# Copies of weight blocks moved to another queue and stage, and banks, decay and exits of the pair units rearranged, in a kernel of three mixers

## The chip, the cores and the metric

One Trainium2 chip (trn2), one core of it. The metric is the device time of one execution, in microseconds; lower is better. The two kernels are compared as medians of runs on the same chip.

## The reference, cut to what matters

The input is x of 1024 rows by 1024 features, fp32. A first block of two layers, each a mixer and a squared-ReLU MLP, is followed by a second block with gated linear attention (GLA). Only the second block is touched in what it computes; the first one is where the weight blocks are prepared.

```python
def first_block(...):        # layer 0: windowed attention + memory attention, MLP
    ...                      # layer 1: LRU + memory attention, MLP; d_ff = 4096
def _layer(x, w_in, ...):    # second block
    h = x @ w_in
    q, k, v, gate_a, alpha_low, pool_in, gate_b, merge_logits = split(h)
    log_alpha = log_sigmoid(alpha_low @ w_alpha_up + b_alpha) / GATE_TAU
    G = cumsum(log_alpha)                       # within a chunk
    decay = exp(-abs(G[t] - G[s]))
    o = chunked attention of q, k, v with decay # 4 heads
    y_a = rms(o) * silu(gate_a)
    y_b = (trailing means of pool_in - pool_in) @ w_pool * silu(gate_b)   # 4 windows
    g_a, g_b = sigmoid(merge_logits + b_merge)
    y = (g_a * (y_a @ w_proj_a) + g_b * (y_b @ w_proj_b)) @ w_out
    return layernorm(alpha * x + y)
```

## The kernel before

Every fp32 product runs on TensorE (PE) as three products of fp32r halves: high by high, low by high, high by low. The engines' programs are written out by hand, one function for each engine, and meet in counted semaphores. Each engine works its program in order: a wait holds everything behind it on that engine, and DMA queues of SP and of POOL are worked in the order of issue in their programs.

The stages in order of time are: projections and attention of layer 0 , MLP 0, the LRU layer, MLP 1, then the pair units with GLA and pooling, the projections of the second block, and the layer norm. In the MLPs and pair units, a 2x2 block product is made with 7 products instead of 8, which need sums of weight blocks.

The weights of the second block are the array pair_blocks: 26 pair units (UNITS), each of 4 blocks of 256 KB in HBM. The sums that the 7 products need are in sum_blocks, of the same size. They are made by DMA alone: a copy of pair_blocks to sum_blocks (13 DMAs of two units, function copy_blocks), and then eight accumulating DMAs (add_blocks), which add blocks to blocks in place. Both are issued by POOL: the copies one at a time at odd h in the chunks of MLP 0 (L1138 to L1140), the additions behind each other at the beginning of the LRU layer (L1160), each one behind the one before it. SP reads the first sums in load_raw with n = 2, and waits there for all of them.

SP also issues the weight jobs (wraw), the exchanges of key and query rows that the rotary embedding needs (exchange, L802 and L803: rows are swapped between partitions), the operands of the MLPs (load_shared, L851), the raw blocks of the pair units (load_raw, L924) and the streamed half of their operand (load_streamed, L932).

In the key path of layer 0, the exchange of keys is followed by three operations of DVE (L3230 to L3232), then by four casts of ACT (L2329), and then ACT copies the V projection out of PSUM (L2178), which PE transposes (turned, L1497).

A pair unit has 7 products p1 to p7 with 4 parts each, 84 matmuls. Unit i writes three of four PSUM banks a, d and e (unit_banks). ACT copies four results per unit to a staging tile (pair_step, L2888) and DVE adds the rest (pair_exit, L3985 to L4001), and then scales rows with the norm (L3969, L3970). Even and odd units have different orders of products. Raw blocks become cell_hi by ACT (L2874) and cell_lo by POOL (L1200). Units 0 to 19 run between the parts of the four GLA heads, products of a unit at each phase. In a head, DVE makes the differences of G (difference, L3863), ACT makes exp of it (decay, L2761 on: two Exp of 512 columns a step, one each for the later and the earlier half, since the sign of the difference differs), and DVE multiplies q and k by it. Steps 1 to 7 are done this way, step 8 with one Exp.

Units 20 to 22 run beside pooling: pool_sums (L3790) makes the trailing mean of one half of a window group on DVE with a scan and four more operations, and PE multiplies with the pooling weights (L2036). In the program of DVE the exits of the next unit stand between the two pool_sums of a group. Units 22 to 25 hold the gates of branch b; there ya_low (L4029) makes the low half of y_a for the projection after.

Of the kernel before, what the change touches and what calls it, by code (L numbers as in the profile page):

```python
# [25 lines left out]
S = 1024  # L26
# [218 lines left out]
KV_SAVED, KV_IN, T_LOW = 160, 32, 2 * EARLY  # L245
# [3 lines left out]
SUM_COPIES = UNITS // 2  # L249
SUM_PARTS = ((0, 0, 7), (0, 7, 14), (0, 14, 20), (0, 20, 26), (1, 0, 13), (1, 13, 26), (2, 0, 13), (2, 13, 26))  # L250
SUM_STEPS = SUM_COPIES + len(SUM_PARTS)
# [13 lines left out]
def copies_before(i):  # L265

    return 4 * i


def unit_banks(i):  # L270

    a, d, e, free = 0, 2, 1, 3
    for n in range(i):
        a, d, e, free = (free, d, a, e) if n % 2 else (free, a, d, e)
    return a, d, e
# [60 lines left out]
def build(nc, xT, memT, pos, wjobs, up_units, down_pairs, down_units, lru_w, alpha_w, alpha_up, pool_w, vec, const, masks, pair_masks,  # L336
          inv_count, ln_rows, pair_blocks, sum_blocks, scratch, gate_tiles, ya_tiles, kv_tiles, operand_tiles, out):
    with ExitStack() as ctx:
# [422 lines left out]
        def _(sp):  # L761
# [53 lines left out]
            loads(MEM_JOBS // 2 + 1, START["q"] // 2, w_split)  # L815
            sp.wait_ge(zeroed, 2)
# [36 lines left out]
            def load_units(l):  # L853
# [14 lines left out]
                sp.wait_ge(kv_saved, 32 + (l + 1) * 64)  # L868
# [66 lines left out]
            def around_pairs():  # L935
# [22 lines left out]
                for n in range(8, 7 * UNITS):  # L958
                    load_raw(n)
                    if n % 7 == 4 and n > 8:  # L960
                        load_streamed(n // 7 - 1)
# [28 lines left out]
        def _(pool):  # L990
# [111 lines left out]
            def copy_blocks(step):  # L1102

                if step:
                    pool.wait_ge(sums_made, step * 16)
                pool.dma_start(rows_of(sum_blocks, 2 * step, 2 * step + 2, 0, 4), rows_of(pair_blocks, 2 * step, 2 * step + 2, 0, 4))\
                    .then_inc(sums_made, 16)

            def add_blocks(step):

                pool.wait_ge(sums_made, (SUM_COPIES + step) * 16)
                kind, first, last = SUM_PARTS[step]
# [8 lines left out]
            def mlp_weights(l):  # L1121
# [12 lines left out]
                for c in range(CHUNKS):  # L1134
                    if c:
                        for h in range(2 if c in WHOLE else 4):
                            unit_weights(l, c, h)
                            if l == 0 and h % 2:  # L1138
                                copy_blocks(2 * (c - 1) + h // 2)
# [19 lines left out]
            for step in range(len(SUM_PARTS)):  # L1159
                add_blocks(step)  # L1160
# [43 lines left out]
            for k in range(4, 8):  # L1204
                pool.tensor_tensor(TX[:, k, HALF:S], X[:, k, HALF:S], TX[:, k, 0:HALF], ALU.subtract).then_inc(early_lo, 1)
# [46 lines left out]
        def _(pe):  # L1252
# [717 lines left out]
            def pair_part(q):  # L1970
# [6 lines left out]
                bank = {"p1": a, "p6": a, "p7": a, "p5": d, "p3": d, "p2": e, "p4": e}[name]  # L1977
                start = name in ("p1", "p5", "p2", "p4")
                copied, left = copies_before(i), 4 * i - 4
                if k == 0:  # L1980
                    if name == "p1":
                        if i < 2:
                            pe.wait_ge(evac["dve"], BASE["gla"]["dve"] + 5 + i)
                        else:
                            pe.wait_ge(m_exit, READ + left)
                    elif j == 1:
                        if i:
                            pe.wait_ge(m_exit, READ + left + (2 if first else 3))
                    elif name == "p6":
                        pe.wait_ge(m_x, COPIED + copied + 1)  # L1990
                    elif name == "p5":
                        if i:
                            pe.wait_ge(m_exit, READ + left + (3 if first else 4))
# [6 lines left out]
                    elif name == "p4":  # L2000
                        pe.wait_ge(m_exit, READ + 4 * i + 1)
                    pe.wait_ge(m_lo, USED + n + 1)
                if i == 0 and name == "p6":
                    pe.wait_ge(early_lo, T_LOW + 2 + k + 1)
# [121 lines left out]
        def _(act):  # L2126
# [606 lines left out]
            def gla():  # L2733
# [27 lines left out]
                def decay(h, step):  # L2761
                    dec = decs[step % 2][:]
                    act.wait_ge(g_diff, h * STEPS + step)
                    if step < STEPS:
                        size = SPAN >> (step - 1)
                        blocks = dec.rearrange("p (b n) -> p b n", n=size)
                        later = blocks[:, :, size // 2:size]
                        act.activation(later, later, ACT.Exp, scale=1.0 / TAU)
                        dec = blocks[:, :, 0:size // 2]
# [24 lines left out]
                def head(h):  # L2794
# [13 lines left out]
                    else:  # L2808
                        wait_apart(act, job_done, START["gla"] + 4)
                        for k in range(4):  # L2810
                            act.copy(Hhi[:, k, HALF:S], X[:, k, HALF:S]).then_inc(m_uh, 1)
                        act.wait_ge(g_diff, 1)
                        values(h, 0)
                        decay(h, 1)
# [1439 lines left out]
```

## Time and profile before

| | us |
|---|---|
| median of 3 runs | 3346.47 |
| lowest, highest | 3342.10, 3351.80 |
| the profiled execution, own time | 3346.47 |
| its span on the core | 3344.7 |

The mean granted clock of TensorE in the profiled execution was 0.994. Of the span PE is busy 98%, DVE 61%, POOL 46% and ACT 45%; of the chain that ended last, 80% is on PE. The profile's busy share tells which engine fills the time; where time can be won or lost is seen in the waits of PE, and in what other engines do at these places. PE's idle time is spread over many places. DMA traffic is 425.56 MB over the span, a mean of 127 GB/s.

### The profile page before, as it was taken

To read this page: it belongs to the slowest core of one execution; us is meant where nothing else is said; L and a number is where in the kernel's file an instruction comes from. 1 tells how busy PE (TensorE), PEld (TensorE's weight loads), DVE (VectorE), ACT (ScalarE), POOL (GpSimd) and SP (SyncE) were. 2 spreads that over 40 slices of the span, in tenths; PEclk is the share of its full clock that TensorE was granted. 3 is DMA by queue.
4 is the path that set the end of the run, shared out by engine and by line. 5 is a ranking of instruction groups with operands and counts; after the bars stand their busy time and mean duration, and the time that the engine had idled before them with its cause. 6 is when DMAs were issued, how large, how long until landed. Compare 5 with 4: busy or idle time off the path is not lost.

```text
span 3344.7 us, 43234 instructions
## 1 busy us (share of the span) xinstructions
PE 3261.7 (98%) x15426; PEld 2680.3 (80%) x15426; DVE 2045.7 (61%) x2598; ACT 1517.6 (45%) x2700; POOL 1524.1 (46%) x1073
## 2 busy tenths in 40 slices
PE   8999999999999999999999999999999999989999
PEld 7778888888888887777888888887788888757887
DVE  6666761854444487785285444448868768755455
ACT  6446660544444445764144444444555455324011
POOL 1121114467777740024346777774744434434250
PEclk9999999999999999999999999999999999999999
DMA  5010013334444449921232232334355555535241
GB/s 219 20 45 17 18 41 97 142 121 156 151 168 173 175 152 217 200 60 51 93 134 101 101 111 103 119 114 157 126 180 180 169 182 192 173 108 213 94 151 63
DMA packets 128574, 425.56 MB, mean 127 GB/s; under 512 B 12384, under 2 KB 16992, under 8 KB 111232
## 3 DMA queue, kind: packets, MB, share of 16 engines
q1 hardware_dynamic: 109248, 319.73, 28.4%
q0 software_dynamic: 6992, 54.53, 6.0%
q10 hardware_dynamic: 12144, 48.83, 4.0%
q8 instruction: 112, 1.84, 0.2%
q14 instruction: 78, 0.64, 0.1%
HBM read 382.93 MB, written 93.32 MB: 142 GB/s over the span
## 4 chain that ended last, share of the span: by engine, by line
PE 80%; DVE 7%; ACT 5%; issue 4%; POOL 2%; DMA 1%; ACTq 0%; SPq 0%; DVEq 0%; POOLq 0%
PE G L1273 21%; PE G L2013 12%; PE AUX L1680 12%; PE G L1743 10%; PE G L1767 4%; PE G L2074 3%; PE G L1512 2%; PE AUX L1574 2%; PE AUX L1905 2%; PE AUX L1793 2%; POOL slot_lo L1045 1%; PE AUX L1641 1%; PE AUX L1564 1%; PE AUX L2036 1%; PE G L1395 1%
## 5 line engine op out<-in xcount | busy, mean ns | idle before, releaser
L1200 POOL TENSOR_TENSOR cell_lo<-pair_raw,cell_hi 128x512 fp32r<-128x512 f32 x182 | 291.6, 1604 | 387.2 <-ACT cell_hi L2874 386.8
L996 POOL CAST whi<-wraw 128x1024 fp32r<-128x1024 f32 (+1 forms) x69 | 69.8, 1011 | 577.6 <-PE G L1273 238.3
L1273 PE MATMUL G<-Hhi,whi 128*128 128x512 f32 x720 | 295.7, 411 | 5.5 <-DVE Hlo L3439 2.8
L1273 PE MATMUL G<-Hhi,wlo 128*128 128x512 f32 x720 | 282.0, 392 | 0.0
L1273 PE MATMUL G<-Hlo,whi 128*128 128x512 f32 x720 | 282.0, 392 | 0.0
L1045 POOL TENSOR_TENSOR slot_lo<-raw_even,slot_hi 128x512 fp32r<-128x512 f32 x156 | 207.7, 1333 | 114.7 <-ACT slot_hi L2460 113.1
L1045 POOL TENSOR_TENSOR slot_lo<-raw_odd,slot_hi 128x512 fp32r<-128x512 f32 x156 | 204.9, 1318 | 102.6 <-ACT slot_hi L2460 102.6
L3663 DVE TENSOR_TENSOR X<-G,X 128x1024 f32<-128x1024 f32 x120 | 146.7, 1223 | 142.4 <-PE G L1743 142.4
L2013 PE MATMUL G<-Hhi,cell_hi 128*128 128x512 f32 x520 | 214.1, 412 | 8.9 <-POOL cell_lo L1200 4.0
L2013 PE MATMUL G<-Hhi,cell_lo 128*128 128x512 f32 x520 | 204.1, 393 | 0.0
L2013 PE MATMUL G<-Hlo,cell_hi 128*128 128x512 f32 x520 | 203.9, 392 | 0.0
L2460 ACT CAST slot_hi<-raw_odd 128x512 fp32r<-128x512 f32 x156 | 97.1, 623 | 185.9 <-PE G L1743 121.5
L1680 PE MATMUL AUX<-b_hi,slot_lo 128*128 128x512 f32 x448 | 174.3, 389 | 0.0
L1680 PE MATMUL AUX<-b_hi,slot_hi 128*128 128x512 f32 x448 | 174.3, 389 | 0.0
L1680 PE MATMUL AUX<-b_lo,slot_hi 128*128 128x512 f32 x448 | 174.3, 389 | 0.0
L2874 ACT CAST cell_hi<-pair_raw 128x512 fp32r<-128x512 f32 x182 | 113.1, 622 | 126.7 <-PE G L2013 125.5
L1273 PEld LDWEIGHTS G<-Hhi,whi 128*128 128x128 f32 x720 | 136.1, 189 | 39.1 <-issue 4.3
L2460 ACT CAST slot_hi<-raw_even 128x512 fp32r<-128x512 f32 x156 | 97.1, 623 | 141.3 <-PE G L1743 95.0
L1273 PEld LDWEIGHTS G<-Hlo,whi 128*128 128x128 f32 x720 | 136.2, 189 | 31.1 <-issue 4.3
L1273 PEld LDWEIGHTS G<-Hhi,wlo 128*128 128x128 f32 x720 | 136.2, 189 | 28.9
L998 POOL TENSOR_TENSOR wlo<-wraw,whi 128x1024 fp32r<-128x1024 f32 (+1 forms) x69 | 154.3, 2237 | 5.5
L1743 PE MATMUL G<-d_hi_t,slot_hi 128*128 128x512 f32 x384 | 150.8, 393 | 1.1
(606 smaller groups left out, 9525.4 us busy)
## 6 DMA issues: line engine op xcount, KB each, us to landing
wraw<-wjobs SPq DMA_DIRECT2D x96, 512.0 KB, 3.6
b_hi<-operand_tiles SPq DMA_DIRECT2D x60, 512.0 KB, 6.4
b_lo<-operand_tiles SPq DMA_DIRECT2D x60, 512.0 KB, 7.1
sum_blocks<-pair_blocks POOLq DMA_DIRECT2D x13, 2048.0 KB, 10.1
pair_raw<-sum_blocks SPq DMA_DIRECT2D x104, 256.0 KB, 2.7
Hhi<-operand_tiles SPq DMA_DIRECT2D x52, 512.0 KB, 6.6
Hlo<-operand_tiles SPq DMA_DIRECT2D x52, 512.0 KB, 8.5
pair_raw<-pair_blocks SPq DMA_DIRECT2D x78, 256.0 KB, 3.9
```

Of the source, the lines that this page charges most:

```text
L998: pool.tensor_tensor(wlo[:, par, 0:kt], wraw[:, par, 0:kt], whi[:, par, 0:kt], ALU.subtract)\
L1045: pool.tensor_tensor(slot_lo[slot_of(n)][:], raw, slot_hi[slot_of(n)][:], ALU.subtract).then_inc(m_lo, 1)
L1200: pool.tensor_tensor(cell_lo[n % 3][:], pair_raw[n % 8][:], cell_hi[n % 3][:], ALU.subtract).then_inc(m_lo, 1)
L1273: mm = pe.matmul(G[:, par if psum is None else psum, cols], w[:, par, k, :], x[:, k, cols], start=(i == 0 and j == 0), stop=(i == kt - 1 a ...
L1680: mm = pe.matmul(AUX[:, bank, :], a[slot_of(n)][:, w], x[:, k, :], start=(start and k == 0 and i == 0), stop=(k == 3 and i == 2), skip_gro ...
L1743: mm = pe.matmul(G[:, par, i * HALF:(i + 1) * HALF], a[slot_of(n)][:, w], x[h][op][:], start=(start and h == 0 and s == 0), stop=(h == 1 a ...
L1767: mm = pe.matmul(down_bank(c, m)[:, cols], a[slot_of(n)][:, w], x[k][:, cols], start=(k == 0 and i == 0), stop=(k == 3 and i == 2))
L2013: mm = pe.matmul(bank_of(bank), y[n % 3][:, w], pair_operand(x, part, k), start=(start and k == 0 and at == 0), stop=(k == 3 and at == 2), ...
L2074: mm = pe.matmul(G[:, t % 2, half * 512:(half + 1) * 512], x[:, k, tokens], w[half][:, k, :], start=(k == 0 and j == 0), stop=(k == KT - 1 ...
L2460: act.copy(slot_hi[slot_of(n)][:], src).then_inc(m_hi, 1)
L2874: act.copy(cell_hi[n % 3][:], pair_raw[n % 8][:]).then_inc(m_hi, 1)
L3663: ins = dve.tensor_tensor(x, bank, x, ALU.add)
```

## The change

It has seven parts.

1. The copies to sum_blocks are issued by SP, four DMAs (7, 7, 6 and 6 units), right behind the weight jobs of loads(...) up to START["q"] // 2 and ahead of the exchange of keys. They count in kv_saved.
2. The additions are twelve accumulating DMAs (sum_step: three kinds in each of four groups of units; kind 0 writes two blocks of a unit, kinds 1 and 2 one), issued by POOL at the places in MLP 0 where the copies were.
3. In the pair units, p4 of an even unit adds on top of p7 in bank a, so that ACT's copy of p7 and DVE's add of x21 are not there; p4 then waits for the exit of the product before. Banks are a fixed table with a period of four units.
4. decay: a step applies Abs to all 1024 columns and then Exp to them, instead of an Exp on each half. In head 0 it is ahead of the four Hhi copies.
5. POOL makes TX of the last four K tiles with one operation of 128x2048 instead of four of 128x512.
6. load_streamed is issued behind raw block n % 7 == 5 instead of 4.
7. In pooling, all exits of a unit come first and then both pool_sums; the exits of unit 22 are in gates. In the last unit, six ya_low stand ahead of exits 4, 5 and 6.

```diff
--- before.py
+++ after.py
@@ -242,13 +242,12 @@
 HIGHS, LOWS = highs_to(2, 0, 0), tiles_to(2, 0, 0)
-KV_SAVED, KV_IN, T_LOW = 160, 32, 2 * EARLY
+KV_SAVED, KV_IN, T_LOW = 224, 32, 2 * EARLY
 RAWS = (first_raw(2, 0), first_raw(2, 1))
...
 PAIR_BLOCKS = {"a22": 0, "a21": 1, "a11": 2, "a12": 3}
-SUM_COPIES = UNITS // 2
-SUM_PARTS = ((0, 0, 7), (0, 7, 14), (0, 14, 20), (0, 20, 26), (1, 0, 13), (1, 13, 26), (2, 0, 13), (2, 13, 26))
-SUM_STEPS = SUM_COPIES + len(SUM_PARTS)
+SUM_GROUPS = ((0, 7), (7, 14), (14, 20), (20, 26))
+SUM_STEPS = 3 * len(SUM_GROUPS)
 UNIT_ORDER = (UP_ORDER[1], UP_ORDER[0])
@@ -264,15 +263,12 @@
 
-    return 4 * i
+    return 7 * (i // 2) + 3 * (i % 2)
 
...
 
-    a, d, e, free = 0, 2, 1, 3
-    for n in range(i):
-        a, d, e, free = (free, d, a, e) if n % 2 else (free, a, d, e)
-    return a, d, e
+    return ((0, 2, 1), (3, 2, 1), (0, 2, 3), (1, 2, 3))[i % 4]
 
@@ -813,6 +809,9 @@
             loads(MEM_JOBS // 2 + 1, START["q"] // 2, w_split)
+            sp.wait_ge(kv_saved, 32)
+            for first, last in SUM_GROUPS:
+                sp.dma_start(rows_of(sum_blocks, first, last, 0, 4), rows_of(pair_blocks, first, last, 0, 4)).then_inc(kv_saved, 16)
             sp.wait_ge(zeroed, 2)
@@ -865,7 +864,7 @@
                 sp.wait_ge(m_used, use_of(l, 0, 1, 3) + 1)
-                sp.wait_ge(kv_saved, 32 + (l + 1) * 64)
+                sp.wait_ge(kv_saved, 32 + len(SUM_GROUPS) * 16 + (l + 1) * 64)
                 load_shared(0)
@@ -957,7 +956,7 @@
                     load_raw(n)
-                    if n % 7 == 4 and n > 8:
+                    if n % 7 == 5 and n > 8:
                         load_streamed(n // 7 - 1)
@@ -1099,17 +1098,14 @@
 
-            def copy_blocks(step):
-
+            def sum_step(step):
+
+                group, kind = divmod(step, 3)
+                first, last = SUM_GROUPS[group]
                 if step:
                     pool.wait_ge(sums_made, step * 16)
-                pool.dma_start(rows_of(sum_blocks, 2 * step, 2 * step + 2, 0, 4), rows_of(pair_blocks, 2 * step, 2 * step + 2, 0, 4))\
-                    .then_inc(sums_made, 16)
-
-            def add_blocks(step):
-
-                pool.wait_ge(sums_made, (SUM_COPIES + step) * 16)
-                kind, first, last = SUM_PARTS[step]
+                else:
+                    pool.wait_ge(kv_saved, 32 + len(SUM_GROUPS) * 16)
                 if kind == 0:
@@ -1135,8 +1131,8 @@
                             unit_weights(l, c, h)
-                            if l == 0 and h % 2:
-                                copy_blocks(2 * (c - 1) + h // 2)
+                            if l == 0 and h % 2 and 2 * (c - 1) + h // 2 < SUM_STEPS:
+                                sum_step(2 * (c - 1) + h // 2)
                     if c in WHOLE:
@@ -1156,8 +1152,6 @@
             split(START["lru"] + 2, START["lru"] // 2 + 1, 0, True)
-            for step in range(len(SUM_PARTS)):
-                add_blocks(step)
 
@@ -1201,8 +1195,7 @@
             pool.wait_ge(m_uh, HIGHS + 3)
-            for k in range(4, 8):
-                pool.tensor_tensor(TX[:, k, HALF:S], X[:, k, HALF:S], TX[:, k, 0:HALF], ALU.subtract).then_inc(early_lo, 1)
+            pool.tensor_tensor(TX[:, 4:8, HALF:S], x22_, TX[:, 4:8, 0:HALF], ALU.subtract).then_inc(early_lo, 1)
             pair_low(1)
@@ -1974,23 +1967,25 @@
                 a, d, e = unit_banks(i)
-                bank = {"p1": a, "p6": a, "p7": a, "p5": d, "p3": d, "p2": e, "p4": e}[name]
-                start = name in ("p1", "p5", "p2", "p4")
-                copied, left = copies_before(i), 4 * i - 4
+                bank = {"p1": a, "p6": a, "p7": a, "p5": d, "p3": d, "p2": e, "p4": a if first else e}[name]
+                start = name in ("p1", "p5", "p2") or (name == "p4" and not first)
+                copied, left = copies_before(i), copies_before(i - 1)
                 if k == 0:
...
                             pe.wait_ge(evac["dve"], BASE["gla"]["dve"] + 5 + i)
+                        elif first:
+                            pe.wait_ge(c_row[1], i - 1)
                         else:
...
                         if i:
-                            pe.wait_ge(m_exit, READ + left + (2 if first else 3))
+                            pe.wait_ge(m_exit, READ + left + (2 if first else 1))
                     elif name == "p6":
...
                         if i:
-                            pe.wait_ge(m_exit, READ + left + (3 if first else 4))
+                            pe.wait_ge(m_exit, READ + left + 3)
                         else:
@@ -1998,10 +1993,10 @@
                     elif name == "p4":
-                        pe.wait_ge(m_exit, READ + 4 * i + 1)
+                        pe.wait_ge(m_exit, READ + copied + 2)
                     pe.wait_ge(m_lo, USED + n + 1)
-                if i == 0 and name == "p6":
-                    pe.wait_ge(early_lo, T_LOW + 2 + k + 1)
+                    if i == 0 and name == "p6":
+                        pe.wait_ge(early_lo, T_LOW + 3)
                 if i == 0 and name == "p5":
@@ -2762,11 +2757,7 @@
                     if step < STEPS:
-                        size = SPAN >> (step - 1)
-                        blocks = dec.rearrange("p (b n) -> p b n", n=size)
-                        later = blocks[:, :, size // 2:size]
-                        act.activation(later, later, ACT.Exp, scale=1.0 / TAU)
-                        dec = blocks[:, :, 0:size // 2]
+                        chain.link(act.activation(dec, dec, ACT.Abs))
                     act.activation(dec, dec, ACT.Exp, scale=-1.0 / TAU).then_inc(g_exp, 1)
@@ -2806,12 +2797,11 @@
                     else:
+                        decay(h, 1)
                         wait_apart(act, job_done, START["gla"] + 4)
...
                             act.copy(Hhi[:, k, HALF:S], X[:, k, HALF:S]).then_inc(m_uh, 1)
-                        act.wait_ge(g_diff, 1)
                         values(h, 0)
-                        decay(h, 1)
                         for k in range(4):
@@ -2879,7 +2869,8 @@
                 copies = {"p1": (0, 0, a), "p6": (0, 1, a), "p5": (1, 1, d)}
-                copies["p4" if i % 2 else "p7"] = (1, 0, e if i % 2 else a)
+                if i % 2:
+                    copies["p4"] = (1, 0, e)
                 if name in copies:
@@ -3975,10 +3966,10 @@
                 x11, x12, x21, x22_ = (st[:, row, col * HALF:(col + 1) * HALF] for row in range(2) for col in range(2))
-                out, copied = 4 * i, copies_before(i)
+                out, copied = copies_before(i), copies_before(i)
                 if j in ((1, 4, 5, 6) if first else (4, 5, 6)):
                     dve.wait_ge(m_used, USED + n + 1)
-                    dve.wait_ge(m_x, COPIED + copied + (1 if j == 1 else 4))
+                    dve.wait_ge(m_x, COPIED + copied + (((1, 3, 3, 3)[(1, 4, 5, 6).index(j)]) if first else 4))
                 if j == 1 and first:
@@ -3996,25 +3987,20 @@
                     if first:
-                        dve.tensor_tensor(x21, bank_of(e), x21, ALU.add).then_inc(m_exit, 1)
+                        scaled(to, x22_, slice(HALF, S), scale)
+                        scaled(to, bank_of(a), slice(0, HALF), scale).then_inc(c_row[row], 1)
                     else:
                         dve.tensor_tensor(x11, bank_of(e), x11, ALU.add).then_inc(m_exit, 1)
-                    dve.wait_ge(m_exit, READ + out + 4)
-                    scaled(to, st[:, row, :], slice(0, S), scale).then_inc(c_row[row], 1)
+                        dve.wait_ge(m_exit, READ + out + 4)
+                        scaled(to, st[:, row, :], slice(0, S), scale).then_inc(c_row[row], 1)
                     dve.wait_ge(c_row[row], i + 1)
...
             def pooling():
-                first = 7 * (GATE_UNIT - KV + 1)
-                for j in range(7):
-                    pair_exit(first + j)
                 for g, w in list(enumerate(WINDOWS))[1:]:
-                    following = first + 7 * g
-                    pair_exit(following + 1)
-                    pool_sums(g, w, 0)
-                    pair_exit(following + 4)
-                    pool_sums(g, w, 1)
-                    pair_exit(following + 5)
-                    pair_exit(following + 6)
+                    for j in range(7):
+                        pair_exit(7 * (GATE_UNIT - KV + g) + j)
+                    for par in range(2):
+                        pool_sums(g, w, par)
 
@@ -4029,18 +4015,19 @@
                 dve.wait_ge(p_pool, 2 * KV)
-                for i in range(1, KV):
+                for i in range(KV):
                     for j in range(7):
-                        if j == 1:
+                        if i and j == 1:
                             if i == 1:
...
                                 gated(i - 1, par)
+                        if i + 1 == KV and j >= 4:
+                            ya_low(2 * (j - 4))
+                            ya_low(2 * (j - 4) + 1)
                         pair_exit(7 * (GATE_UNIT + i) + j)
-                        if i + 1 == KV and j in (4, 5):
-                            ya_low(j - 4)
                 dve.nop().then_inc(evac["dve"], 2 * UNITS)
-                for k in range(2, KT):
+                for k in range(6, KT):
                     ya_low(k)
...
```

## Rows read from the trace of the kernel before

**Rows 1.** The page, part 1: busy time, share of the span, instructions of each engine.

```profile
PE 3261.7 (98%) x15426; PEld 2680.3 (80%) x15426; DVE 2045.7 (61%) x2598; ACT 1517.6 (45%) x2700; POOL 1524.1 (46%) x1073
```

**Rows 2.** The waits of the PE: in total, how often, longest, in us.

```profile
PE AUX L2036 <- issue: 11.8, 3, 4.1
```

**Rows 3.** The page, part 6: DMA issues, KB each, us from issue to landing.

```profile
wraw<-wjobs SPq DMA_DIRECT2D x96, 512.0 KB, 3.6
...
sum_blocks<-pair_blocks POOLq DMA_DIRECT2D x13, 2048.0 KB, 10.1
...
pair_raw<-pair_blocks SPq DMA_DIRECT2D x78, 256.0 KB, 3.9
```

**Rows 4.** Three windows: busy us of each engine, PEclk, DMA share, GB/s.

```profile
1155.70:1160.70 5.00, 5.00 (x24) 4.14 (x23) 1.88 (x2) 0.81 (x3) 4.84 (x5) 1.00 1.02 426
1306.00:1316.00 10.00, 10.00 (x39) 6.94 (x38) 9.16 (x8) 5.96 (x6) 0.00 (x0) 1.00 1.01 209
2929.40:2932.80 3.40, 2.83 (x4) 1.30 (x5) 3.26 (x5) 0.00 (x0) 0.00 (x0) 0.50 0.23 75
```

**Rows 5.** DMA issues between 3015.9 and 3019 us, columns as in rows 3.

```profile
ya_raw<-ya_tiles SPq DMA_DIRECT2D x4, 1024.0 KB, 10.3
pair_raw<-pair_blocks SPq DMA_DIRECT2D x3, 256.0 KB, 13.6
```

**Rows 6.** Timelines of SP, DVE, ACT, PE, 140 to 194 us: start, duration, operation.

```profile
141.88 0.33 SPq L794 DMA_DIRECT2D wraw<-wjobs  x1
...
171.82 1.22 DVE L3230 TENSOR_TENSOR T<-partners_k,sin 128x1024 f32<-128x1024 f32 x1 [0.84 <-DMA partners_k<-T]
...
178.22 4.27 ACT L2329 CAST keys_hi<-T 64x1024 fp32r<-64x1024 f32 x4
188.20 1.01 ACT L2178 COPY T<-G 128x1024 f32<-128x1024 f32 x1 [5.71 <-PE G L1273]
...
193.35 1.03 PE L1497 MATMUL AUX<-cst,T 128*128 128x128 f32 x8
```

**Rows 7.** Timelines of SP and PE, 844 to 871 us, in MLP 0.

```profile
845.42 0.33 SPq L844 DMA_DIRECT2D raw_odd<-up_units  x1
...
858.31 0.43 SPq L851 DMA_DIRECT2D b_lo<-operand_tiles  x1
...
851.36 0.39 PE L1680 MATMUL AUX<-b_hi,slot_hi 128*128 128x512 f32 x1
```

**Rows 8.** DMA issues between 1286 and 1287 us.

```profile
wraw<-wjobs SPq DMA_DIRECT2D x1, 512.0 KB, 10.8
```

**Rows 9.** Timeline of ACT at the start of head 0.

```profile
2386.20 1.01 ACT L2775 COPY vtok<-AUX 128x1024 f32<-128x1024 f32 x1 [8.20 <-DVE dec L3863]
...
2388.52 0.63 ACT L2768 ACTIVATE dec<-dec 128x512 f32<-128x512 f32 x1
```

**Rows 10.** Timelines of DVE and PE in unit 2.

```profile
2456.82 0.68 DVE L3985 TENSOR_TENSOR T<-G,T 128x512 f32<-128x512 f32 x1
...
2455.77 0.39 PE L2013 MATMUL G<-Hhi,cell_hi 128*128 128x512 f32 x1
```

**Rows 11.** Timelines of SP and PE at a streamed operand, 2622 to 2640 us.

```profile
2626.97 0.43 SPq L932 DMA_DIRECT2D Hhi<-operand_tiles  x1
...
2629.32 0.33 SPq L924 DMA_DIRECT2D pair_raw<-sum_blocks  x1
...
2637.51 0.39 PE L2013 MATMUL G<-Hhi,cell_hi 128*128 128x512 f32 x1
```

**Rows 12.** DMA issues between 2626.8 and 2629.5 us.

```profile
Hlo<-operand_tiles SPq DMA_DIRECT2D x2, 512.0 KB, 9.2
```

**Rows 13.** Timeline of DVE at a pool sum, 2905 to 2931 us.

```profile
2912.73 2.70 DVE L3795 TENSOR_TENSOR_SCAN csum<-unit,T 128x1024 f32<-128x1024 f32 x1
...
2921.34 0.69 DVE L3985 TENSOR_TENSOR ya<-G,ya 128x512 f32<-128x512 f32 x1
```

**Rows 14.** Timeline of DVE at the last unit.

```profile
3060.23 3.27 DVE L4029 TENSOR_TENSOR ya_lo<-ya_raw,ya_hi 128x1024 fp32r<-128x1024 f32 x1
```

## The prediction

> **What bounds the kernel now.** I read the page first: its shares of busy time, then the PE's waits, then the DMA issues by kind. After that I went to the timelines of SP, DVE, ACT and PE at each place that the diff touches. TensorE is busy for 98% of the span [rows 1], so the end moves only where the PE stops or restarts. Idle time of another engine is worth nothing unless it ends in such a stop. The PE's longest list entry by total is three waits of about 4 us at the pooling matmuls, L2036 [rows 2]. The thirteen copies on POOL's queue land in 10.1 us each and run beside matmuls; a weight job of 512 KB lands in 3.6 us, a raw block of 256 KB in 3.9 us [rows 3]. The sum is made in the time of the profiled execution: 3346.47 us with a span of 3344.7, and that execution is also the median of the three runs.
>
> **Part 1: the copies on SP's queue, in front of the key exchange.** The change takes 13 copies off POOL and issues four on SP, right behind the weight job of 141.88 [rows 6]. They carry 26 units x 4 blocks x 256 KB = 27.26 MB. One copy of this kind running alone moved 426 GB/s with the 16 DMA engines full (DMA share 1.02) [rows 4]. So they need 27.26 MB / 426 GB/s = 64 us, from about 145 to 209. Next in SP's program comes the exchange of keys (L802, L803). In the kernel before, DVE has the exchanged keys at 171.82 [rows 6]. Is a later transfer of a queue held by an earlier one? The profile answers: three 256 KB blocks issued behind four of 1024 KB on SP's queue landed in 13.6 us, later than the big ones' 10.3 [rows 5], against 3.9 alone [rows 3]. So the exchange lands at about 209 + 2 = 211 (the 2 is an estimate, below the 3.6 of a larger job [rows 3]).
>
> From there the chain is serial. DVE rotates in three operations of 1.22 each, 3.7 us. ACT casts the keys, 4.27, and in its order the copy of the V projection, 1.01, is behind these casts [rows 6]. The transposes of that copy (L1497) are in the PE's order at 193.35 [rows 6]. They would start at 211 + 3.7 + 4.3 + 1.0 + 0.3 = 220.3, so the PE stands for 220.3 - 193.35 = 27 us. After stops of some 4 us the granted clock fell to 0.50 for 3.4 us (third row of [rows 4]), which costs half of that: +1.7. I take **+28.6**. Everything behind the exchange, the next weights and the query exchanges, is shifted by the same amount, and I see no second loss. Lower end: zero, if a queue did not hold; upper end below.
>
> The Trainium skill ("HBM Reference", Specifications) gives about 716 GB/s for one HBM domain. By that the 54.5 MB read and written would need 76 us, not 64, and the stop would be about 39; the row above shows 426 GB/s copied, which is 852 read and written, so I take the row.
>
> **Part 2: the additions inside MLP 0.** The eight accumulating DMAs ran in the LRU stage; there POOL waited for them, and I find no wait of the PE for it, so taking them away from there returns nothing. Now twelve steps stand at the twelve places (L1138 to L1140) where POOL issued copies, some 38 us apart. A step of two blocks and seven units writes 3584 KB. Accumulation runs at 209 GB/s with full DMA engines (second row of [rows 4]): 17.6 us. While it runs, SP's transfers are slow: a 512 KB job took 10.8 us instead of 3.6 [rows 8, 3]. What is on the path there is the shared operand: SP issues b_hi/b_lo four times until 858.31, POOL's place in that chunk lies by SP's raw_odd of 845.42, and the products that began at 851.36 use the operand from about 851.4 + 16.4 = 867.8 [rows 7]. A transfer of four times 512 KB beside a 17.6-us accumulation from 846 on has 9.5 us, where it needs 10.8 and more. Only two of the twelve places combine such a step with a reload of the operand: 6 us for the seven-unit step, 3 us for the six-unit one: **+9** (0 to 15; 0 if the load is quick enough, 15 if single-block steps bite as well).
>
> **Part 3: the GLA units, heads 0 to 3.** (a) In head 0 ACT now makes decay(0,1) ahead of its copies, and waits for DVE there. In the kernel before ACT stood 8.20 us for DVE's decay and then made the values copy (1.01) at 2386.20, the Exp at 2388.52 [rows 9]. The four Hhi copies of 512 columns used to lie inside that 8.20; now they are behind it, 4 x 0.6 = 2.4 by the neighbouring operation of 0.63 [rows 9]. And the decay itself is longer by (d)'s 1.1. The merged subtraction on POOL (four 128x512 to one 128x2048) saves 0.7 at most, and its semaphore comes once, when all is done, so I leave it at 0. p6 of unit 0 is 2.4 + 1.1 late: **+3.5**. (b) In even units p4 accumulates in bank a, and must wait for the exit of product 4. In unit 2 DVE began that exit at 2456.82, held by decay work, and ends it 0.68 later; p4 starts at 2455.77 [rows 10]. So p4 would wait 2457.5 - 2455.8 = 1.8. The same pair of rows gives 1.8 at unit 12 and 1.7 each at units 4 and 14, four units in all; at the other even units DVE is in time: **+7**. The copy of p7 by ACT and the add of x21 by DVE that go away are not on the PE's path: worth 0. (c) The streamed operand is issued one raw block later: 2629.32 instead of 2626.97 [rows 11], 2.35 us. The last Hlo of such a group lands in 9.2 us [rows 12], at about 2637.7, when the PE takes it (2637.51, [rows 11]); no cover is left in the fullest units, elsewhere 0.3 to 2 us is. One unit with 2.4, and the rest of two more, 0.2 and 0.75, that fall together with head starts: **+2.5**. (d) The decay had two Exp of 512 columns, 0.63 each; now an Abs and an Exp of 1024, about 1.01 each by the copy of that width [rows 9]: 0.8 more, and 0.3 for the link between them (my estimate), 1.1 us per step. That is hidden by ACT's idle time, except at the starts of heads 1 to 3, where the last head's ya_away is behind decay(1): 3 x 1.1 = **+3.3**. Sum of part 3: **+16**. Bounds: 0, if DVE and ACT shift with the PE's new waits so that one wait pays for the next; 25 if they do not share at all.
>
> **Part 4: pooling and tail.** Two pool sums are now back to back. One takes 8.6 us of DVE (2912.73 to 2921.34) [rows 13]. What goes: 12 us of waits [rows 2] and four half-clock stretches like the one above, 4 x 1.5, together up to 18.3 us. What comes: the next unit's exit 4 is behind two sums, 17 us, and its p4 now waits for that exit. For unit 20 I get 8.4 us at about 2922, with one such wait left at units 21 and 22, 3.5 to 3.9: up to unit 23 a net -5.4. Units 23 and 24 then pay 1.8 and 2.2 for the streams of (c). At the end six ya_low operations stand ahead of the last exits; beside transfers one takes 3.27 [rows 14] and PE waits for the exits: +5.5. Sum: -5.4 + 1.8 + 2.2 + 5.5 = **+4** (-18 to +12).
>
> **Sum.** 28.6 + 9 + 16 + 4 = 57.6; 3346.5 + 57.6 = **3404 us**.
>
> **The rivals.**
> Slower still: the four copies do not reach 426 GB/s. For it: copies of 2048 KB issued one behind the other land in 10.1 us each [rows 3], which at 13 is 131 us; then the exchange lands at 278, the stop is 94 and the time 3346.5 + 94 + 1.7 + 29 = 3471. Against it: that landing includes waiting for shared DMA engines. A copy at 76 us gives 3416. Range of this case 3416 to 3471.
> The exchange is not held: each DMA engine serves the short transfer between packets of the long one. Against: [rows 5]. Then part 1 is 0 and the time is 3346.5 + 29 = 3375, and 3366 if the additions are covered too.
> The other side, faster: the only large stalls that the change can end are those of the pooling stage, 18.3 us. If exit 4 is still done before p4 asks for it, since DVE works off both sums before the next unit's exits matter, nothing comes in exchange: 3346.5 - 18.3 = 3328. It decides only where the exchange isn't held, as 18 is below 27.
> The change moves work only: copies and additions lie beside matmuls before and after, and parts 3 and 4 cancel. Then the time is that of before, 3346.
>
> **How the numbers follow.** Forecast as summed 0.60; its own range 3388 to 3425 (part 2 between 0 and 15, parts 3 and 4 together off by 10 either way, since their bounds hardly meet). Slower still 0.15; exchange not held 0.18 (of it 0.04 within the bound); the faster rival 0.07. Range **3360 to 3445**: it takes in the second rival and the lower half of the first. A measurement here tells 0.3%, 10 us, from no change. Faster 0.07; same 0.05; slower 0.88.
>
> **What would show it.** Part 1: the copies' landing at about 209, DVE's first rotation at 211, and a single wait of the PE at L1497 of about 27 us. If that wait is absent, the forecast is wrong by most of its size. Part 2: waits at L1680 for b_hi/b_lo at two places, 3 to 6 us. Part 3: waits at L2013 for DVE's exit at units 2, 4, 12, 14, and for the streamed Hlo. Part 4: the waits at L2036 gone, and one of about 8 us at unit 20's p4. The largest risk is the queue: how fast the copies run, and whether the exchange is behind them.

## The result, and the profile after

| | us |
|---|---|
| before, median of 4 runs | 3345.80 (3342.10 to 3351.80) |
| changed, median of 4 runs | 3428.64 (3422.17 to 3431.33) |
| changed over before | 1.0243, 95% interval 1.0222 to 1.0265 |
| span of the changed kernel's profiled execution | 3427.6 |

The change costs 83 us. The forecast was 3404 (+57.6), its own range 3388 to 3425, the wide range 3360 to 3445. The measured time lies in the wide range and just outside the narrow one, and nearly all of the 25 us that the sum missed are at one term, the copies.

The waits of the PE in the changed kernel, those of the steps in question (engine, line, what it waited for: us in total, times, longest):

```profile
PE AUX L1490 <- ACT T L2173: 51.5, 1, 51.5
PE AUX L1877 <- ACT vtok L2766: 11.1, 1, 11.1
PE G L1266 <- DVEq L4029: 10.5, 1, 10.5
PE G L2008 <- DMA Hlo<-operand_tiles: 9.3, 10, 1.4
...
PE G L2008 <- DVE T L3976: 6.0, 4, 1.6
PE G L2008 <- DVE ya L3976: 5.6, 1, 5.6
...
PE AUX L1673 <- DMA b_lo<-operand_tiles: 4.5, 2, 3.7
```

The entry of [rows 2] has gone from the list and one of 51.5 us stands at its head. L1490 is the transpose that [rows 6] show at 193.35. Its timelines in the changed kernel, SP, DVE, ACT and PE:

```profile
142.42 0.33 SPq L790 DMA_DIRECT2D wraw<-wjobs  x1
142.97 37.72 SPq L814 DMA_DIRECT2D sum_blocks<-pair_blocks  x4
180.79 0.67 SPq L798 DMA_DIRECT2D partners_k<-T  x1
181.50 22.53 SPq L799 DMA_DIRECT2D partners_k<-T  x1
...
235.75 1.22 DVE L3221 TENSOR_TENSOR T<-partners_k,sin 128x1024 f32<-128x1024 f32 x1 [64.22 <-DMA partners_k<-T]
...
240.24 4.24 ACT L2324 CAST keys_hi<-T 64x1024 fp32r<-64x1024 f32 x4 [61.32 <-DVE T L3223]
244.50 1.01 ACT L2173 COPY T<-G 128x1024 f32<-128x1024 f32 x1
...
245.57 1.97 PE L1490 MATMUL AUX<-cst,T 128*128 128x128 f32 x8 [51.47 <-ACT T L2173]
```

The chain is the one that the prediction wrote down, link by link: exchange, rotation, casts, copy, transposes. Only its start is late, 235.7 instead of 211. Four windows of the same kernel say why (busy us of PE, PEld, DVE, ACT, POOL, then granted clock, DMA share, GB/s):

```profile
145.00:165.00 20.00, 17.87 (x101) 14.67 (x99) 11.07 (x44) 6.85 (x25) 3.12 (x2) 1.00 1.00 326
165.00:185.00 20.00, 20.00 (x81) 16.37 (x82) 2.62 (x3) 5.37 (x5) 3.70 (x3) 0.91 0.99 311
185.00:205.00 20.00, 9.10 (x41) 7.20 (x39) 0.00 (x0) 0.00 (x0) 0.00 (x0) 0.78 0.99 310
205.00:225.00 20.00, 0.00 (x0) 0.00 (x0) 0.00 (x0) 0.00 (x0) 0.00 (x0) 0.50 0.98 305
```

The DMA engines are full throughout (the share is the last column but one) and move 305 to 326 GB/s, not the 426 of [rows 4]. The last two columns must be read together: a share of 0.98 with fewer bytes means that each packet takes longer.

Both kernels have 15426 matmuls, so the start of the n-th in one can be set against the n-th of the other. The distance between them, after and before, changes like this:

| place | distance after it, us | its step | forecast |
|---|---|---|---|
| attention, up to MLP 0 | +55.8 | 55.8 | 28.6 |
| MLP 0, at two reloads of b_hi/b_lo (5.2, 2.4) | +63.4 | 7.6 | 9 |
| heads 0 to 3, with units 0 to 19 | +85.0 | 21.6 | 16 |
| pooling, units 20 to 23 | +74.8 | -10.2 | -5.4 |
| units 23 to 25 and tail | +82.9 | 8.1 | 9.5 |

### The profile page after: what moved, and what is told of

Same layout as the page of the kernel before. It is cut to its first block, busy times and chain, and to the rows that moved or that the text cites. A ratio compares the mean times of both kernels' runs of the same rounds, so it can differ in the third digit from the quotient of the medians.

```text
span 3427.6 us, 43217 instructions
## 1 busy us (share of the span) xinstructions
PE 3271.4 (95%) x15426; PEld 2685.3 (78%) x15426; DVE 2049.2 (60%) x2598; ACT 1535.6 (45%) x2687; POOL 1522.9 (44%) x1061
## 3 DMA queue, kind: packets, MB, share of 16 engines
q0 software_dynamic: 3520, 27.26, 3.9%
## 4 chain that ended last, share of the span: by engine, by line
PE 72%; DVE 9%; ACT 5%; issue 4%; DMA 4%; POOL 3%; another core or an unknown queue 2%; SPq 0%; ACTq 0%; DVEq 0%; POOLq 0%
PE G L1266 19%; PE AUX L1673 11%; PE G L1736 10%; PE G L2008 8%; PE G L1760 4%; PE G L2069 3%; DMA Hlo<-operand_tiles 2%; PE G L1505 2%; PE AUX L1567 2%; PE AUX L1786 2%; PE AUX L1898 1%; POOL slot_lo L1044 1%; PE AUX L1634 1%; PE AUX L1557 1%
```

## The experiments

Each is compared with runs of the kernel before on the same chip (median 3344.8 to 3346.1 us). The experiments ran on three chips, so a difference between two of them can carry about 1 us of that.

**pool_queue.** The four copies on POOL's queue.

```diff
-            for first, last in SUM_GROUPS:            # SP, ahead of the exchange
-                sp.dma_start(copy of the group)
+            for first, last in SUM_GROUPS:            # POOL, ahead of its splits from START["k"] on
+                pool.dma_start(copy of the group).then_inc(sums_made, 16)
```

> The changed kernel (3428.6 us) with its four copies issued on POOL's queue at the same stage instead of SP's, nothing else moved. Theory A, the order of SP's queue makes the stop of 51.5 us at L1490: the stop goes or shrinks to under 10 us and the time is about 3428.6 - 50 = 3376 to 3386. Theory B, the copies use up the DMA engines, whatever the queue: the exchange is slow all the same, the stop stays above 30 us, and the time stays above 3405. The rate of the copies tells a second thing: about 310 GB/s here too if the rate belongs to the size of the copies, about 420 if it belongs to SP's queue.

Measured: 3413.37 us, ratio 1.0205 (1.0188 to 1.0222). The time is as theory B says (above 3405), the sign is neither's: the wait at L1490 is gone and another of 36 us has come. The wait of the PE between 130 and 300 us, POOL's timeline, and a window while the first copy ran:

```profile
PE G L1262 <- POOL wlo L994: 36.3, 1, 36.3
```

```profile
100.44 1.10 POOL L1023 DMA_DIRECT2D sum_blocks<-pair_blocks  x1
127.19 0.94 POOL L1023 DMA_DIRECT2D sum_blocks<-pair_blocks  x1 [25.64 <-issue]
153.61 0.83 POOL L1023 DMA_DIRECT2D sum_blocks<-pair_blocks  x1 [25.48 <-issue]
175.84 0.81 POOL L1023 DMA_DIRECT2D sum_blocks<-pair_blocks  x1 [21.40 <-issue]
```

```profile
106.00:124.00 18.00, 18.00 (x105) 15.41 (x105) 12.66 (x35) 8.66 (x30) 0.00 (x0) 1.00 0.99 325
```

Each further copy was issued 0.3 us after the one ahead of it had landed (landings at 126.9, 153.3 and 175.5), and meanwhile POOL's splits of weights stood still. Theory A isn't tested on the exchange itself, since it came at 206, when the last copy had landed (199.7). What was tested is the rate: between 106 and 124 us this queue moved 325 GB/s. So the low rate doesn't belong to SP's queue. Two weight jobs that SP issued beside the last copy took 10.8 and 12.4 us instead of 3.6: slower by 8, not by tens.

**sp_13.** Thirteen copies of two units instead of four.

```diff
-            for first, last in SUM_GROUPS:
-                sp.dma_start(rows_of(sum_blocks, first, last, 0, 4), ...)
+            for n in range(13):
+                sp.dma_start(rows_of(sum_blocks, 2 * n, 2 * n + 2, 0, 4), ...)
```

> The changed kernel with the copies cut into thirteen of two units (2048 KB) on SP's queue, as large as those of the kernel before. If the 310 GB/s comes from the size and shape of the four copies: they run at about 420 GB/s, the last lands near 209 us, the stop at L1490 is 27 us and the time about 3404. If it belongs to the queue or to copying so much in one go: the rate stays near 310, the stop near 51 us and the time within 5 us of 3428.6.

Measured: 3425.86 us, ratio 1.0239 (1.0222 to 1.0256); the wait at L1490 is 49.0 us. Its window from 165 to 225 us, columns as above:

```profile
165.00:225.00 60.00, 26.90 (x119) 21.92 (x117) 2.62 (x3) 4.79 (x5) 3.44 (x2) 0.76 0.99 328
```

The copies are as large as those that made 426 in [rows 4] and run at 328. So it isn't the size of a single copy. Here, though, they were issued one behind the other, so that several were under way at a time, where [rows 4] had one alone.

**burst_mlp.** The kernel before, its copies in four pieces at the old places in MLP 0, on POOL's queue.

```diff
-SUM_COPIES = UNITS // 2
+SUM_COPIES = 4
...
-                                copy_blocks(2 * (c - 1) + h // 2)
+                                copy_blocks((2 * (c - 1) + h // 2) // 3)      # at every third place
```

> The kernel before with its thirteen copies in MLP 0 made by four of 7, 7, 6 and 6 units, on POOL's queue and at the same places, a while apart. It asks where 426 GB/s went. If a copy is fast only at its beginning (309 ns for each 8 KB packet in the 2048 KB copies of the kernel before, about 400 ns in the early copies of the changed kernel): about 309 at first and 390 to 410 from some microseconds on, 23 us or more for 7168 KB. If the stage or the queue made it slow: 309 ns throughout, 17 to 18 us for 7168 KB. The time isn't what is asked; 3346 to 3360.

Measured: 3358.21 us, one run, so no interval. Windows at the second of the four copies (issued at 846.8) and at the third:

```profile
850.80:852.80 2.00, 2.00 (x10) 1.68 (x9) 0.73 (x1) 0.14 (x1) 1.92 (x2) 1.00 1.04 438
855.00:860.00 5.00, 5.00 (x24) 4.14 (x23) 0.00 (x0) 2.21 (x4) 3.43 (x4) 1.00 1.01 328
978.00:980.00 2.00, 2.00 (x10) 1.68 (x9) 0.73 (x2) 1.14 (x3) 2.00 (x2) 1.00 1.00 410
982.00:988.00 6.00, 6.00 (x28) 4.92 (x28) 5.66 (x7) 3.89 (x7) 4.76 (x5) 1.00 1.00 333
```

So it is neither the stage nor the queue: both are those of [rows 4], the beginning is the same, and from 4 us on the copy runs at 328 to 333 GB/s. In the packets' own records an 8 KB packet takes 309 ns in the first 2 us and 390 to 410 ns after 4.

Elapsed time alone doesn't explain it either. A copy of 2048 KB in the kernel before has packets from 1155.9 to 1161.3, and in the third to fifth microsecond, where the 7168 KB copy (first packet at 851.0) has slowed, it has not. The two windows, of the kernel before and of burst_mlp:

```profile
1158.91:1160.91 2.00, 2.00 (x11) 1.65 (x10) 0.17 (x1) 0.34 (x1) 1.92 (x2) 1.00 0.97 406
```

```profile
854.01:856.01 2.00, 2.00 (x11) 1.65 (x10) 0.24 (x1) 0.26 (x1) 1.92 (x3) 1.00 1.03 332
```

What the slow copies have in common (7168 KB in one, or several of 2048 KB under way together) is that more than 2048 KB of copying was outstanding at once. That is what the runs show, and not a cause. For the forecast it is enough: the rate in [rows 4] is true of a single 2048 KB copy and was stretched thirteen-fold.

The long copies had a price of their own here. The PE waited for an operand that SP loads beside them, which the kernel before does not:

```profile
PE AUX L1681 <- DMA b_lo<-operand_tiles: 12.0, 4, 4.3
```

**keys_first.** The copies behind both exchanges of keys.

```diff
-            (four copies)
             exchange(partners_k[:], T[:, 0, :])
             load(START["q"])
             exchange(partners_k[:], Q[0][:, 0, :])
+            (four copies)
             for n in range(1, 4):
                 load(START["q"] + n)
```

> The changed kernel (3428.6 us) with the four copies moved on SP's queue behind both exchanges of keys; nothing else differs. Theory, each transfer on SP's queue waits for those ahead of it: the keys arrive as in the kernel before, the wait at L1490 goes; the next transfer behind the copies, the weight job of 512 KB, is now the late one, so a stop of 50 to 75 us appears at the split of that job (PE waiting for POOL's wlo), and the time stays within 3410 to 3450. Rival, the exchange alone was sensitive and weights are loaded early enough: no stop over 20 us, time under 3400.

Measured: 3442.66 us, ratio 1.0288 (1.0271 to 1.0305). The waits of its PE between 130 and 300 us begin with:

```profile
PE G L1505 <- POOL wlo L997: 61.0, 1, 61.0
```

The stop has gone over to the transfer that is now next in the queue, the weight job, and is longer than before. SP's timeline (the job issued at 197.19 landed 72 us later, where such a job takes 3.6):

```profile
180.09 17.06 SPq L821 DMA_DIRECT2D sum_blocks<-pair_blocks  x4
197.19 45.84 SPq L795 DMA_DIRECT2D wraw<-wjobs  x2
```

The order on SP's queue, not something about the exchange, sets who pays. Together with pool_queue, where such a job on the other queue than the copies lost 8 us, this shows the wait to be for the copies ahead on the same queue.

**moves_only and units_only.** Parts 1 and 2 alone on the kernel before, and parts 3 to 7 alone. The edit of each is the hunks of the diff that belong to it: of the first KV_SAVED, SUM_GROUPS, the four copies, sum_step and its calls; of the second all others.

> The kernel before (3345.8 us) with parts 1 and 2 of the change alone: copies on SP's queue, additions in MLP 0. By the traces of the two kernels, parts 1 and 2 account for 63 us of 83 (56 at the copies, 7.6 in MLP 0): about 3409. If the pair units' parts made the difference: under 3375.

> The changed kernel with copies and additions as in the kernel before, so parts 3 to 7 alone. By the traces: +18.9 in the GLA units, -7.4 in pooling, +8.1 in the last units, so 3345.8 + 19.6 = 3365. Forecast by the terms of the prediction: 3345.8 + 16 + 4 = 3366. Rival: without the early copies the pair units gain, below 3346.

Measured: moves_only 3407.84 us (ratio 1.0184, 1.0167 to 1.0201), units_only 3370.71 us (1.0075, 1.0058 to 1.0092): +63 and +26 against the kernel before on their chip. Added they make 89 against 83 measured; about 5 us are shared. Both halves of the change lose by themselves.

**adds_lru.** moves_only with the additions in the LRU stage.

```diff
-                            if l == 0 and h % 2 and 2 * (c - 1) + h // 2 < SUM_STEPS:
-                                sum_step(2 * (c - 1) + h // 2)
...
+            for step in range(SUM_STEPS):       # where add_blocks stood
+                sum_step(step)
```

> Parts 1 and 2 alone (3407.8 us) with the twelve additions issued in the LRU stage, where the kernel before has them. The traces put 8 to 9 us of the time on the additions in MLP 0 (waits of the PE for b_lo). If that is their whole price: 3399 to 3401. If additions in the LRU stage have a price of their own there: 3404 or above.

Measured: 3400.89 us (1.0164, 1.0148 to 1.0180), 7 us less (8 if each is taken against the kernel before on its chip). moves_only has waits for b_lo in MLP 0, this one has none:

```profile
PE AUX L1677 <- DMA b_lo<-operand_tiles: 4.7, 4, 3.0
```

**stream_4, head_old, three_undone.** On units_only: the streamed load at its old place; decay and head 0 as before; and both, with ya_low in its old place too.

```diff
# stream_4
-                    if n % 7 == 5 and n > 8:
+                    if n % 7 == 4 and n > 8:
# head_old
-                        chain.link(act.activation(dec, dec, ACT.Abs))
+                        (the two Exp of 512 columns)
-                        decay(h, 1)             # ahead of the Hhi copies
+                        decay(h, 1)             # behind values(h, 0)
```

> Parts 3 to 7 alone (3370.7 us) with the streamed operand loaded behind raw block 4 again. The PE's 13 waits for Hlo sum to 12.1 us. If the place of the load is their cause: at most 2 such waits, and the time about 3370.7 - 12 = 3359. By the prediction, which gave this part 2.5 us: 3368. If other traffic holds the operand back: no change.

> Parts 3 to 7 alone (3370.7 us) with the decay of the kernel before (two Exp of 512 columns) and its place behind the Hhi copies in head 0. The trace has +4.8 us at the start of head 0, and little at the other heads. Prediction's terms: 3.5 + 3.3 = 6.8, so 3364. If only head 0's order mattered: 3366. If the decay is hidden altogether: 3370.

> Parts 3 to 7 alone (3370.7 us) with three things undone together: the streamed load behind raw block 4 again, decay and head order as before, ya_low in its old place. What is left is the p4 in bank a, POOL's merged subtraction and the pooling order. If the effects add: 3370.7 - 15.7 - 11.9 - 6.5 = 3336.6, that is pooling's gain less about 2 to 7 us for p4's waits. If they share a cause, more remains: 3340 or above.

Measured: stream_4 3355.00 us (1.0026, 1.0016 to 1.0036), 15.7 less than units_only; head_old 3358.82 (1.0034, 1.0020 to 1.0049), 11.9 less; three_undone 3345.77 (1.0001, 0.9992 to 1.0011), 24.9 less. The first two alone add up to 27.6 already. The third, ya_low, was not undone alone; its share in the expectation, 6.5, is from the trace (a wait of 10.5 that was 4.3). The wait for Hlo in units_only, and in head_old:

```profile
PE G L2011 <- DMA Hlo<-operand_tiles: 12.1, 13, 1.6
```

```profile
PE G L2011 <- DMA Hlo<-operand_tiles: 7.0, 12, 1.1
```

In stream_4 it is gone. head_old takes it from 12.1 to 7.0 without touching a load: slower decay and late loads feed on the same slack, so their prices overlap. What else head_old takes away is at head 0, where units_only has a wait of 11.1 us and head_old, at the same matmul, one of 5.7:

```profile
PE AUX L1880 <- ACT vtok L2769: 11.1, 1, 11.1
```

```profile
PE AUX L1880 <- DVE T L3826: 5.7, 1, 5.7
```

What the banks cost is left in three_undone. Its waits from 2380 to 3000 us contain:

```profile
PE G L2011 <- DVE T L3984: 6.0, 4, 1.6
...
PE G L2011 <- DVE ya L3984: 5.6, 1, 5.6
```

Against pooling_only below, which differs from three_undone by the banks and the merged subtraction, the loss is 10.8 us. The four waits of 6.0 us are new, and the one of 5.6 stands where pooling_only has 5.0. Saving an operation of ACT and one of DVE in each even unit thus cost time here, since PE waits for the exit instead; some 4 us of the loss are not in these two lines.

**pooling_only, pooling_mid.** On the kernel before, the order of part 7 alone (ya_low not moved); and with exit 1 of the next unit between the two sums.

```diff
# pooling_only
+                    for j in range(7):
+                        pair_exit(7 * (GATE_UNIT - KV + g) + j)
+                    for par in range(2):
+                        pool_sums(g, w, par)
# pooling_mid, against it
-                    for par in range(2):
-                        pool_sums(g, w, par)
+                    pool_sums(g, w, 0)
+                    pair_exit(following + 1)
+                    pool_sums(g, w, 1)
```

> The kernel before (3345.8 us) with only the order of part 7 changed: all exits of a unit first, then both pool sums; the exits of unit 22 with the gates. ya_low stays where it was, and p4 of even units doesn't wait for exit 4 there. If the pooling gain is real and only the p4 wait of unit 20 (5.6 us) and its restart ate into it: the three waits at L2036 (11.8 us) shrink to under 3 and the time is 3330 to 3338. If the gain is tied to the other parts, or DVE's late exits stop the PE at p1 instead: 3342 to 3352.

> The kernel with the pooling order alone (3335.0 us), and exit 1 of an even unit put between the two pool sums instead of behind both. There the PE has one wait of 5.0 us in unit 20 for that exit (L3983) and runs slower behind it. If that wait is the rest of the stall: it goes, and the time is 3328 to 3331. If the sum that becomes late by 0.7 us, or exit 4, takes its place: within 2 us of 3335.

Measured: pooling_only 3335.01 us, ratio 0.9963 (0.9949 to 0.9977); pooling_mid 3330.19 us, ratio 0.9950 (0.9936 to 0.9963). The gains, 10.7 and 15.9 us, are under 0.5% and clear of the intervals; both beat both kernels, and pooling_mid is the fastest version here. The wait that pooling_mid takes away, as pooling_only shows it between 2880 and 3000 us, and the exit that it waits for:

```profile
PE G L2013 <- DVE ya L3983: 5.0, 1, 5.0
```

```profile
2928.93 0.69 DVE L3983 TENSOR_TENSOR ya<-G,ya 128x512 f32<-128x512 f32 x1
```

and where that exit stands in pooling_mid, between the end of one sum and the scan of the next:

```profile
2917.26 1.21 DVE L3800 SCALAR_TENSOR_TENSOR pooled<-pooled,T 128x1008 f32<-128x1008 f32 x1
2918.50 0.69 DVE L3983 TENSOR_TENSOR ya<-G,ya 128x512 f32<-128x512 f32 x1
2919.11 2.66 DVE L3795 TENSOR_TENSOR_SCAN csum<-unit,T 128x1024 f32<-128x1024 f32 x1
```

It costs DVE 0.7 us and frees a bank for the PE some 10 us earlier.

## Why the prediction was right or wrong

**Part 1, the copies.** The links of the mechanism came as written, and the size did not. The step that failed is "So they need 27.26 MB / 426 GB/s = 64 us". It took the rate of a five-microsecond window in a 2048 KB copy for the rate of 27 MB. Measured: the last copy landed at 235, 92 us after the first issue, and the stop was 51.5 us, not 27. The difference of 24.5 is nearly the whole miss of 25. The rival "the four copies do not reach 426 GB/s" was what happened, at 0.15 and with a price of 3416 to 3471. Its reason there, the landing pace of 10.1 us, was not the cause: sp_13's copies landed some 6.4 us apart. The prediction's sign, a single wait of about 27 us at the transposes, came as a single wait, in that place and twice as long.

The Trainium skill ("HBM Reference", Specifications) gives about 716 GB/s for a domain. The trace agrees for the sustained rate: copies at 305 to 333 GB/s are 610 to 666 read and written. The 852 read and written, for which the prediction set that figure aside, is seen in single copies of 2048 KB and in the first microseconds of longer ones on POOL's queue. The prediction's estimate by that figure, a stop of 39 us, was nearer than its own and still 12 short.

The restart was mis-sized a little: the granted clock was 0.50 in the stop and just behind it, and the distance between the kernels grew by another 2.6 us there, against 1.7.

**Exchange not held** (0.18) is refuted: the stop was there, and keys_first moved it to another transfer.

**Part 2, the additions.** 7.6 us at two places, 7 to 8 by adds_lru, against 9: right in mechanism, in places and nearly in size.

**Part 3.** The four p4 waits came as named, at units 2, 4, 12 and 14, 6.0 us for 7. Head 0 lost 5.0 for 3.5: one wait of the PE for ACT's copy of vtok, 11.1 us, stands in place of shorter waits, the longest of which was in the kernel before:

```profile
PE G L2013 <- POOL cell_lo L1200: 4.0, 1, 4.0
```

The term that failed is (c), "**+2.5**": the streamed load. The 9.2-us landing was read at one unit, and cover of 0.3 to 2 us was assumed elsewhere without listing each. Up to unit 19 the trace of the changed kernel has seven such waits, 6.4 us. With the 1.8 and 2.2 of part 4 the forecast had 6.5 for the streamed load in all. The waits are ten and 9.3 us in the changed kernel, thirteen and 12.1 us in units_only, and undoing it there gives 15.7 us back. At some units both halves of one operand wait, one behind the other. Decay and head order were 3.5 + 3.3 in the forecast and 11.9 when undone on units_only; part of it goes through the same Hlo waits.

**Part 4.** The three waits at L2036 went and unit 20's p4 waits 5.6 us for exit 4, for 8.4 forecast. The whole up to unit 23 was -10.2 against -5.4. The tail was +8.1 (forecast 9.5), with a wait of 10.5 us at the projection where the kernel before has 4.3:

```profile
PE G L1273 <- DVEq L4042: 4.3, 1, 4.3
```

The faster rival, 3328, was right about the prize: the pooling stage had 16 us to give, which pooling_mid takes. In this change it was paid back elsewhere.

**Luck.** Parts 3 and 4 were forecast at 20 us and came to 19.5 in the changed kernel. That is luck: the heads cost 5.6 more, pooling 4.8 less and the tail 1.4 less, and by themselves the same parts cost 26. Some sums of the prediction also don't come out of the terms beside them: 2.4, 0.2 and 0.75 make 3.35 and not 2.5; 12 us of waits and 4 x 1.5 make 18.0 and not 18.3; 18.3 less 8.4 and 3.9 is 6.0 and not 5.4; and the bounds named for the narrow range give 3385 to 3420. None of these changes the outcome.

What stays open: why a copy slows once more than 2048 KB is outstanding, and whether a copy on POOL's queue would let the exchange through in 10 us. Neither was tried.

## What to carry to other kernels

A bandwidth read from a short transfer is the bandwidth of a short transfer. Before a large copy is costed by it, look for the longest stretch of full DMA engines that the trace has, and put the copy where nobody waits behind it on its queue. The order of issue on a queue tells who is late next: a transfer moved out of one's way only hands the stop to the next one. And a load issued one step later costs nothing at one unit and a microsecond at the next, so slack has to be read unit by unit.

## What the runs showed of the hardware

On POOL's queue a copy of 7168 KB from HBM to HBM began at 410 to 438 GB/s and ran at 328 to 333 from 4 us on, while a single copy of 2048 KB still moved 406 GB/s in its third to fifth microsecond. On SP's queue copies ran at 305 to 328, in pieces of 2048 KB and of 6144 to 7168 KB alike.

SP needed 37.72 us to issue four such copies (0.7 us each for the first two, 16.7 and 19.5 for the others) and 22.53 for half an exchange behind them: with large transfers under way, the issue itself holds the engine. POOL waited 21 to 26 us at each further copy of that size until the one ahead had landed.
